# Down-projection weights in 16 KB rows, and z pieces behind the first eight x tiles

## The diff under test

It has three parts, and bookkeeping for them.

1. `TURNS` now begins with eight times X Z Z, then X X X, in place of five times X Z Z X Z and X Z. From piece 67 on the order is the old one. The numbers in the engines' loops stay.
2. The ring gets a 17th slot (from the up-projection on). In the down-projection, two pieces go together into two adjoining slots where such a pair is free soonest: one DMA of 2 MB in which a partition gets rows 2p and 2p + 1 of 256 rows of `w_down`, 16 KB in one run of memory. 27 pairs of 30 come so; the other three pairs use slots 4 and 5, which do not adjoin, and come piece by piece. SP waits until both slots' pieces are used; PE waits for the whole pair before its first half.
3. `h_folds` takes every second column of 256, so that the hidden values stand in the order of the pairs' rows.

```diff
-TURNS = 5 * "XZZXZ" + "XZ" + 4 * "XCC" + "X" + 8 * "C"
+TURNS = 8 * "XZZ" + 3 * "X" + 4 * "XCC" + "X" + 8 * "C"
...
-RAW_SLOTS = 5 * [ALWAYS] + [AFTER_SCALE, AFTER_DT] + 2 * [AFTER_HI] + [AFTER_CONV, AFTER_LN] + 3 * [AFTER_X] + 2 * [FROM_SSD]
+RAW_SLOTS = 5 * [ALWAYS] + [AFTER_SCALE, AFTER_DT] + 2 * [AFTER_HI] + [AFTER_CONV, AFTER_LN] + 3 * [AFTER_X] + 3 * [FROM_SSD]
...
+DOUBLE_SLOTS = ((0, 1), (2, 3), (7, 8), (9, 10), (11, 16), (12, 13), (14, 15))
+def weight_ring():
+    slot, before = ring(RAW_SLOTS, range(Q_DOWN))
+    last = {s: i for i, s in sorted(slot.items())}
+    double = []
+    for i in range(Q_DOWN, Q_END - 4, 2):
+        both = min(DOUBLE_SLOTS + ((4, 5),), key=lambda both: max(last[s] for s in both))
+        if both in DOUBLE_SLOTS:
+            double.append(i)
...
+        def rows_of_two(i):
+            return w_stream[i:i + 2].rearrange("k p c -> (k p) c").rearrange("(p k) c -> p k c", k=2)
...
+                if i in SECOND:
+                    continue
+                if i in DOUBLE:
+                    sp.wait_ge(used, max(last, RAW_BEFORE[i + 1]) + 1)
...
+                elif i in DOUBLE:
+                    sp.dma_start(double[s][:].rearrange("p (k c) -> p k c", k=2), rows_of_two(i)).then_inc(raw_in[s], 16)
...
-                    last = pe.matmul(ps[:, 6 + b % 2, n * MINE:(n + 1) * MINE], hs_blk[b % 2][:, n * P:(n + 1) * P],
+                    i = Q_DOWN + 4 * b + n
+                    cols = slice(n * P, (n + 1) * P)
+                    if i in DOUBLE:
+                        cols = slice(n * P, (n + 2) * P, 2)
+                    elif i in SECOND:
+                        cols = slice((n - 1) * P + 1, (n + 1) * P, 2)
+                    last = pe.matmul(ps[:, 6 + b % 2, n * MINE:(n + 1) * MINE], hs_blk[b % 2][:, cols],
```

More of the change, by code:

```diff
@@ L109, in ring, with landing @@
     return slot, before
-RAW_SLOT, RAW_BEFORE = ring(RAW_SLOTS, range(Q_END))
+DOUBLE_SLOTS = ((0, 1), (2, 3), (7, 8), (9, 10), (11, 16), (12, 13), (14, 15))
[7 more added lines that the diff above has]
+            double.append(i)
+        for j, s in enumerate(both):
+            slot[i + j], before[i + j] = s, last[s]
+            last[s] = i + j
+    for i in range(Q_END - 4, Q_END):
+        s = min(last, key=last.get)
+        slot[i], before[i] = s, last[s]
+        last[s] = i
+    return slot, before, double
+RAW_SLOT, RAW_BEFORE, DOUBLE = weight_ring()
+SECOND = [i + 1 for i in DOUBLE]
+def landing(i):
+    t = RAW_SLOT[i - 1 if i in SECOND else i]
+    return t, sum(RAW_SLOT[j] == t and j not in SECOND for j in range(1, i + 1))
 HI_SLOT, HI_BEFORE = ring(HI_SLOTS, SPLIT)
@@ L254, in build @@
         raw_at += [slot_c, x_res_at, slot_h, hi_at[2], hi_at[3], a, a + PW, hi_at[0], over_x, over_x + PW,
-                   scan_at, scan_at + PW]
+                   scan_at, scan_at + PW, hi_at[1]]
         hi_at += [b_at]
         raw = [place(f"raw{s}", [P, PW], at=o) for s, o in enumerate(raw_at)]
+        assert all(raw_at[t] == raw_at[s] + PW for s, t in DOUBLE_SLOTS)
+        double = {s: place(f"double{s}", [P, 2 * PW], at=raw_at[s]) for s, t in DOUBLE_SLOTS}
         wlo = [place(f"wlo{s}", [P, PW], F32R, at=o) for s, o in enumerate(raw_at)]
@@ L262, in build @@
         raw_in = [sem(f"raw_in{s}") for s in range(len(RAW_SLOTS))]
-        tail_in = [[sem(f"tail_in{t}_{n}") for n in range(4)] for t in range(Q_END - Q_TAIL)]
         hi_done, low_done, used = sem("hi_done"), sem("low_done"), sem("used")
@@ L274, in build @@
         first_in = [sem(f"first_in{n}") for n in range(4)]
+        tail_in = [first_in] + [[sem(f"tail_in{t}_{n}") for n in range(4)] for t in range(1, Q_END - Q_TAIL)]
         first_hi = sem("first_hi")
@@ L375, in _ @@
                 s, last = RAW_SLOT[i], RAW_BEFORE[i]
-                if last is not None:
+                if i in SECOND:
+                    continue
+                if i in DOUBLE:
+                    sp.wait_ge(used, max(last, RAW_BEFORE[i + 1]) + 1)
+                elif last is not None:
                     sp.wait_ge(used, last + 1)
@@ L398, in _ @@
                     sp.wait_ge(hp_out_done[1], 32)
+                    if raw_at[s] == hi_at[1]:
+                        sp.wait_ge(used, Q_SSD + 9)
                 elif RAW_SLOTS[s] == AFTER_X:
@@ L551, in high @@
                 s = RAW_SLOT[i]
-                act.wait_ge(raw_in[s], 16 * sum(RAW_SLOT[j] == s for j in range(1, i + 1)))
+                act.wait_ge(raw_in[s], 16 * landing(i)[1])
                 if HI_BEFORE[i] is not None:
@@ L1337, in whole_ready @@
             def whole_ready(i):
-                t = RAW_SLOT[i]
-                pe.wait_ge(raw_in[t], 16 * sum(RAW_SLOT[j] == t for j in range(1, i + 1)))
+                t, times = landing(i)
+                pe.wait_ge(raw_in[t], 16 * times)
             def block_piece(i, q, bank, stands):
@@ L1354, in row_piece @@
                 w = raw[RAW_SLOT[i]]
+                if i in DOUBLE:
+                    w = double[RAW_SLOT[i]]
+                elif i in SECOND:
+                    w = double[RAW_SLOT[i - 1]][:, PW:2 * PW]
                 if i < Q_TAIL:
@@ L1359, in row_piece @@
                     if i >= Q_TAIL:
-                        pe.wait_ge(tail_in[i - Q_TAIL][n], 16)
+                        pe.wait_ge(tail_in[i - Q_TAIL][n], 32 if i == Q_TAIL else 16)
                     last = pe.matmul(ps[at:at + MINE, bank(n), :], stands[:, k, :], w[:, n * BLK:(n + 1) * BLK],
```

## What the kernel has to compute

```python
u = rmsnorm(x)
proj = u @ w_in                       # [z | x, B, C | dt | glu]
x, B, C = silu(conv4(x, B, C))        # causal, depthwise
y, h = ssd_scan(x, dt, A, B, C, h0)
ssd_out = rmsnorm(y * silu(z))        # in four groups
conf_out = silu(layernorm(conv31(glu[:, :2048] * sigmoid(glu[:, 2048:]))))
x = x + rmsnorm(concat(ssd_out, conf_out) @ w_out)
x = x + rmsnorm(square(relu(rmsnorm(x) @ w_up)) @ w_down)   # w_down: 8192 x 2048
```

## Baseline

| | us |
|---|---|
| median of three runs | 786.33 |
| the profiled execution | 789.32 |
| its span on the slowest core (6) | 787.0 |
| span of the fastest core (3) | 773.2 |
| PE busy on core 6 | 653.3 |
| DVE busy | 284.2 |
| ACT busy | 202.2 |

### Its profile

One profiled execution on the slowest core, in us unless ns is written; L12 is line 12 of the kernel. 1 busy time (PEld: TensorE's weight loads), 2 busy tenths in 40 slices (PEclk: granted clock), 3 DMA queues, 4 the chain that ended last, 5 costly groups with the idle time before them and its releaser, 6 DMA issues.

```text
span 787.0 us, 7952 instructions; the slowest of 8 cores (773.2 to 787.0 us)
## 1 busy us (share of the span) xinstructions
PE 653.3 (83%) x3304; PEld 322.4 (41%) x3304; DVE 284.2 (36%) x374; ACT 202.2 (26%) x313; POOL 41.6 (5%) x84
## 2 busy tenths in 40 slices
PE   2899999999999999999989867777776666667756
PEld 1456665887777877633233322222221111111111
DVE  4688796978885674386120000000000000000001
ACT  4686654444443653311110100000000000000000
POOL 1102000100111000011100000000000000000000
PEclk9978888999999999999979999999999999999999
DMA  8999999898889999999999999999999999999995
GB/s 249 331 311 320 309 334 328 279 329 289 268 268 319 314 307 308 292 332 308 333 332 345 344 343 332 343 344 340 351 333 343 344 343 336 350 339 341 345 334 173
DMA packets 37871, 251.50 MB, mean 320 GB/s; under 512 B 4644, under 2 KB 4972, under 8 KB 8332
## 3 DMA queue, kind: packets, MB, share of 16 engines
q1 hardware_dynamic: 36168, 246.11, 93.4%
q0 software_dynamic: 1568, 4.73, 2.0%
q10 hardware_dynamic: 100, 0.16, 0.1%
HBM read 248.15 MB, written 3.01 MB: 319 GB/s over the span
## 4 chain that ended last, share of the span: by engine, by line
PE 48%; DMA 45%; DVE 4%; ACT 1%; issue 1%; SPq 0%; DVEq 0%; ACTq 0%
DMA raw<-in_w_stream 42%; PE ps L1348 10%; PE ps L1305 5%; PE ps L1306 5%; PE ps L1307 5%; PE ps L1361 5%; PE ps L1228 4%; PE ps L1229 4%; PE ps L1230 4%; DMA hst<-in_st_ssm 2%; DMA x_res<-in_x_all 1%; DVE wlo L803 1%; PE ps L1394 1%; ACT whi L555 1%; PE ps L1469 0%
## 5 line engine op out<-in xcount | busy, mean ns | idle before, releaser
L1361 PE MATMUL ps<-raw,hid 128*40 128x512 f32 x512 | 129.9, 627 | 64.1 <-DMA raw<-in_w_stream 64.0
L1348 PE MATMUL ps<-raw,xn 128*64 128x512 f32 x512 | 125.1, 620 | 38.7 <-DMA raw<-in_w_stream 37.8
L803 DVE TENSOR_TENSOR wlo<-raw,whi 128x2048 fp32r<-128x2048 f32 x51 | 116.1, 2286 | 38.7 <-ACT whi L555 38.5
L555 ACT ACTIVATE whi<-raw 128x2048 fp32r<-128x2048 f32 x51 | 97.0, 1909 | 26.4 <-DMA raw<-in_w_stream 17.5
L1361 PEld LDWEIGHTS ps<-raw,hid 128*40 128x40 f32 x512 | 29.2, 120 | 164.0 <-DMA raw<-in_w_stream 91.0
L1305 PE MATMUL ps<-xhi,whi 128*128 128x264 f32 x320 | 93.2, 291 | 1.6 <-DVE wlo L803 1.6
L1306 PE MATMUL ps<-xlo,whi 128*128 128x264 f32 x320 | 91.2, 285 | 0.0
L1307 PE MATMUL ps<-xhi,wlo 128*128 128x264 f32 x320 | 91.1, 285 | 0.0
L1348 PEld LDWEIGHTS ps<-raw,xn 128*64 128x64 f32 x512 | 34.8, 140 | 116.4 <-issue 56.6
L1141 DVE TENSOR_TENSOR tmp<-ps,post 104x512 f32<-104x512 f32 x4 | 2.8, 692 | 200.2 <-ACT squares L748 200.2
L1183 DVE TENSOR_TENSOR hid<-hrelu 128x160 f32<-128x160 f32 x16 | 5.2, 326 | 185.6 <-ACT hrelu L777 185.6
(11 more groups left out here) (240 smaller groups left out, 579.1 us busy)
## 6 DMA issues: line engine op xcount, KB each, us to landing
raw<-in_w_stream SPq DMA_DIRECT2D x228, 1024.0 KB, 30.7
raw<-in_w_stream SPq DMA_DIRECT2D x16, 256.0 KB, 11.3
xt<-in_x_all SPq DMA_DIRECT2D x1, 1024.0 KB, 16.8
hst<-in_st_ssm POOLq DMA_DIRECT2D x4, 256.0 KB, 13.3
hs_out<-hs_new POOLq DMA_DIRECT2D x4, 256.0 KB, 9.3
hp_out<-hp_new POOLq DMA_DIRECT2D x4, 256.0 KB, 10.6
xt<-in_x_all SPq DMA_DIRECT2D x1, 768.0 KB, 6.9
x_res<-in_x_all SPq DMA_DIRECT2D x1, 320.0 KB
```

What stands on the lines that cost most here:

```text
L555: act.activation(whi[HI_SLOT[i]][:], raw[s][:], ACT.Copy).then_inc(hi_done, 1)
L803: dve.tensor_tensor(wlo[s][:], raw[s][:], whi[HI_SLOT[i]][:].bitcast(F32), ALU.subtract).then_inc(low_done, 1)
L1348: last = pe.matmul(ps[at:at + TILE, bank, :], stands[:, k, :], w[:, n * BLK:(n + 1) * BLK], start=k < 2, stop=k >= KT - 2)
L1361: last = pe.matmul(ps[at:at + MINE, bank(n), :], stands[:, k, :], w[:, n * BLK:(n + 1) * BLK], start=first, stop=final)
```

## A guess before measuring

PE sets the pace until the last X, then the DMA stream runs without pause. Stalls of +5.3 and rows of -2.7 us on the 786.3 us median gave 789 us, with 782 to 797 for 8 in 10.

## On the chip

The kernel now needs 0.53% more time.

The changed kernel takes 790.37 us (median of 20 executions) against 785.20 us of the kernel before on the same chip. The ratio is **1.0053, 95% interval 1.0037 to 1.0069**: 4.2 us slower (2.9 to 5.4). Executions in which a die ran slower than the other are left out of every ratio in this document.

What follows compares the result with a forecast made beforehand.

Steps and rivals of the forecast that it cites:

- last X + 465 us: Whole kernel: time is when PE uses the last X plus some 465 us, the second part set by DMA rate.
- the queue takes up the stall: Rival at the last X: DMA backlog hides PE's delay, needing landing time of 12 us; 784 us, chance 0.18.
- The first stall: X 61: PE waits for its low part, which stands behind `ln_center` on DVE; 3.7 us.
- the second stall: X 66: PE waits for ACT's copy of 64's products, made after the high part of 67; 1.6 us.
- The rows: Down-projection pairs: 16 KB rows save one row in two, 0.013 us each, halved; -2.7 us.
- The forecast rate: Down-projection: 346 to 351 GB/s in place of 341 to 343, with a DMA share of 1.00.
- long rows run worse: Rival in the down-projection: pairs come at 314 GB/s, 165 us become 180; 807 us, chance 0.12.
- they gain nothing: Rival on the rows: HBM share is the limit or 16 KB moves as two packets; about 792 us, chance 0.22.

Runs made afterwards that it cites:

- less work: The kernel before with the high-by-low-part matmuls left out in three X pieces (third, fifth, seventh): 0.9937 of the kernel before, -4.9 us.
- order alone: The kernel before with only the new `TURNS` order of X and Z, single pieces and 16 slots: 1.0067 of the kernel before, +5.2 us.
- second stall taken away: The changed kernel with ACT copying the products of X 64 ahead of the high part of 67: 1.0028 of the kernel before, +2.2 us.
- the first alone: The changed kernel with DVE centring the mean one turn later, behind the low part of X 61: 0.9998 of the kernel before, -0.2 us.
- the one with none: The changed kernel with the mean centred one turn later and 64's products copied ahead of 67's high part: 0.9965 of the kernel before, -2.7 us.
- pairs alone: The changed kernel with the old `TURNS` order of X and Z: 0.9971 of the kernel before, -2.3 us.
- the first group: Four runs against the kernel before: new order only 1.0067, pairs with old order 0.9971, changed kernel without both stalls 0.9965, pairs in four 2 KB-row DMAs 1.0738.

## Afterwards

### Why the forecast held, and which of its terms did not

**The tie "last X + 465 us"** held. In the changed kernel the distance is 462 to 466 us on the eight cores, and two edits of PE's time in opposite directions came out at the end. With the new order the stretch from piece 32 to the last X is 185.5 us (mean) in place of 180.0, and the time rose by 5.2; with less work it is 174.3, and the time fell by 4.9. The rival in which the queue takes up the stall falls: landing time 7.5 us, order alone +5.2. On two other chips the distance is 467 us, so the 465 is not the same for all.

**The first stall** was put at 3.7 us; PE's wait there is 2.7. The step that failed is "PE does the mean, one Z, and then wants X 61". PE on core 6 around it (start, us, what, idle before), then DVE:

```profile
237.24 0.42 PE L1466 MATMUL ps<-vsum,cst 128*128 128x40 f32 x2
237.58 0.62 PE L1471 MATMUL ps<-zs,fold 128*40 128x512 f32 x1
...
238.04 0.59 PE L1471 MATMUL ps<-zs,fold 128*40 128x512 f32 x1
238.08 2.28 PE L1394 MATMUL ps<-raw,xu 128*64 128x512 f32 x7
243.05 0.39 PE L1351 MATMUL ps<-xhi,whi 128*128 128x264 f32 x1 [2.70 <-DVE wlo L849]
```

```profile
237.69 0.82 DVE L1088 TENSOR_TENSOR vc<-vc,ps 128x640 f32<-128x640 f32 x1 [9.12 <-PE ps L1466]
...
239.40 1.39 DVE L1093 TENSOR_REDUCE vsum<-vsq 128x40 f32<-128x640 f32 x1
240.71 2.28 DVE L849 TENSOR_TENSOR wlo<-raw,whi 128x2048 fp32r<-128x2048 f32 x1
```

DVE does what was worked out, centring and then the low part, done at 243.0. But a fold of z falls between the mean and the Z as well. From its start at 237.58 to the Z's end, 238.08 + 2.28 = 240.36, lie 2.78 us; eight matmuls of a Z alone take 1.94 here, so the fold takes PE 0.84 us: 3.7 - 0.84 = 2.9. I had counted the fold at the second stall and overlooked the one here.

The order alone still cost what I had said, and that was luck: a second thing that I had not seen makes up for the first, **behind the pause the clock falls**. Windows around X 61 (PE busy, PE clock, DMA share, GB/s), first on core 6, then on core 5:

```profile
240.00:244.00 4.00, 1.30 (x8) 1.00 1.04 332
244.00:248.00 4.00, 4.00 (x23) 0.57 0.98 385
```

```profile
240.00:244.00 4.00, 2.81 (x23) 1.00 1.02 326
244.00:248.00 4.00, 4.00 (x31) 1.00 0.98 330
```

From 244.5 to 247.8 us the matmuls of core 6 follow each other at 0.22 us instead of 0.12, which is 1.2 GHz, and X 61 takes 250.60 - 243.05 = 7.55 us. On core 5, after the same pause of 2.7 us, the clock stays at 2.4 GHz and it takes 6.0. So stall 1 costs 2.7 us, and 4.2 where the clock falls. It did so behind this pause on 4 of 8 cores in the changed kernel, on 6 with the order alone and on 5 with the second stall taken away (granted clock 0.94 between 230 and 260 us); over the eight kernels that have the pause, on 37 of 64. The five kernels without it have 1.00 there on all 40 cores. Why the clock falls on one core and not on another behind the same pause, no run shows. The lengths from piece 32 to the last X agree. Here are the second stall alone (core 1), then the first alone on core 4, where the clock stays, and on core 5, where it falls:

```profile
L1351 PE MATMUL ps<-xhi,whi x320: 279/283/391, 127.9 to 309.5; 128*128 128x264 f32 x160
...
L1353 PE MATMUL ps<-xhi,whi x320: 279/283/392, 127.7 to 310.5; 128*128 128x264 f32 x160
...
L1353 PE MATMUL ps<-xhi,whi x320: 279/283/586, 130.1 to 314.4; 128*128 128x264 f32 x160
```

They take 181.6, 182.8 and 184.3 us, against 180.0 without stalls. The time is that of the slowest core, so the larger figure of stall 1 should count; that is argued from these lengths.

**The second stall** was put at 1.6 us and is 1.5; behind it alone the clock stays at 1.00 on all eight cores between 260 and 285 us. With both stalls the stretch takes 184.3 us where the clock stays behind the first and 185.9 where it falls, 4.3 and 5.9 more than without; the forecast's 5.3 lies between. By time the two are worth 4.9 and 2.5 us (each kernel with one stall, against the one with none, each ratio from its own chip; each uncertain by 1.6).

**The rows** were put at -2.7 us, from 0.013 us a row, halved. The pairs alone gave -2.3 (-3.3 to -1.2). The mechanism is right, the size was probably too high: at the 0.008 us a row measured with 2 KB rows, 54 x 4 = 216 rows fewer are 1.7 us, and 0.7 to 0.9% of 165 us, by the rate, are 1.2 to 1.5. In the first group the distance from the first load to the end is 464.4 us with 8 KB rows and 463.3 and 464.3 with 16 KB rows, 0.1 to 1.1 less. By rate and distance the rows' term is then between 0.1 and 1.7 us in place of 2.7, and with the order at +5.2 this would make up most of the 1.6 us by which the sum was low; the time of the pairs alone does not exclude 2.7. The forecast rate, 346 to 351 GB/s, was not reached: the mean of eight cores in the changed kernel is 343.4. The price had come from the 312 GB/s in the last window of the earlier trace rows; the runs show short rows cheaper than that window made them, and what else slows it was not looked at.

**The rivals on the rows.** That long rows run worse falls with the pairs alone. That they gain nothing because a share of HBM is the limit falls too: on one chip 2 and 16 KB rows run at 321 and 342 to 343 GB/s, on another 8 and 16 KB rows at 339 and 342, so the row length still tells in the rate. By the HBM Reference of the Trainium skill (Specifications (TRN2)) the limit would lie at about 358 GB/s for each of two cores; the highest mean here is 344.8, and no run shows what is beyond.

**What stays open.** The kernel with four DMAs of 2 KB rows lost 41 us for which neither the rows (12 us) nor the number of DMAs (nothing) account. Each of its DMAs reads 2 KB out of every 8 in memory; whether that is the cause was not tried. Nor was it tried whether the adjoining partitions cost their time in writing or in reading.

### What to carry to other kernels

Where one engine's progress starts a stream that then never pauses, every microsecond of that engine ahead of the start comes back at the end, so a reorder there is costed by walking each side job that hangs on a piece's number past its new neighbours, folds included. A pause of PE may be paid twice, as the wait and as slower matmuls behind it (2.7 and 1.5 us here). A pair of long rows is worth its 0.8% of rate only if nothing is given back elsewhere: here the pairs alone were 0.3% faster than the kernel before, and the order that came with them took twice that away.

### What the runs showed of the hardware

Three things I had not expected.

- A pause of 2.70 us on PE was followed by 3.3 us at 1.2 GHz on 37 of 64 cores (the two pairs of windows above); the pause of 1.5 us, where it came alone, on none of 8.
- DMAs of 512 KB with 16 KB rows into 32 adjoining partitions ran at 222 GB/s (205 to 259 over the cores) with the engines' share at 1.01, and at 343 GB/s when the 32 partitions were every fourth one. The Trainium skill, SBUF — State Buffer (Door 1: The DMA port swizzle), says that DMA bandwidth depends on how many of 16 ports the partitions reach, and that bits 2 to 4 and bit 6 of the partition's number choose the port. By that rule 32 adjoining partitions reach 8 ports and every fourth partition reaches all 16; the rates agree with it, 222 and 343 GB/s.
- Rows of 2 KB in place of 16 KB cost 0.008 us a row and engine, and going from 8 to 16 KB rows still gave 0.7 to 0.9% of the rate with all cores streaming (339.1 to 342.0 and 342.1 to 344.5 GB/s).
